# Later squares, later weight loads and one issuing engine in the prefix stage of a hybrid attention block

### What is the reference?

```python
def hybrid_layer(x, norm_gain, w_in, w_gate_up, b_gate, rel_bias, sinks, gla_norm_gain, w_out):
    h = rmsnorm(x, norm_gain)
    q_a, k_a, v_a, z_a, q_g, k_g, v_g, z_g, r_g = jnp.split(h @ w_in, idx, axis=-1)
    attn = sliding_window_attention(q_a, k_a, v_a, sinks, rel_bias) * jax.nn.silu(z_a)   # window 128
    gk = jax.nn.log_sigmoid(r_g @ w_gate_up + b_gate) / 16.0      # r_g: 16 ranks, gk: 4 heads x 64
    o = gla_chunked(q_g, k_g, v_g, gk)                            # state = decay * state + k^T v
    gla = rmsnorm(o, gla_norm_gain) * jax.nn.silu(z_g)
    return x + jnp.concatenate([attn, gla], axis=-1) @ w_out      # then a final rmsnorm
```

### What was edited?

Five edits, all in the start and in the loop over the pairs:

- ScalarE sums the squares of both tiles of the next pair after the log gate of this one, the second of them after the hi part of x and the copy of its keys; before, the first came ahead of the ranks, and the second right behind the log gate.
- In the iteration q = 2 the transposes of the ranks stand behind the first half of a state product, as in the later iterations; before, they stood ahead of it.
- In the last iteration VectorE makes the lo part of the ranks ahead of the own scan and of a split of weights.
- The first two weight pieces (512 KB each) and the first own tile of x (512 KB) are loaded in iteration 2; before, in iterations 0 and 1.
- The four pieces of the key weights are all issued by SyncE, the first one ahead of the first tile of x; before, three of them were issued by ScalarE.

```diff
@@ -461,14 +461,9 @@

         W_EARLY = [(g, kt) for g in (G_KVQG, G_V) for kt in range(0, KT, 2)]
         PIECES = [[], [], [], W_EARLY[0:2], W_EARLY[2:3], W_EARLY[3:4], W_EARLY[4:6], W_EARLY[6:8]]
-        LOADS = [W_EARLY[0:1], W_EARLY[1:2], [], W_EARLY[2:4]] + [W_EARLY[n:n + 1] for n in range(4, 8)]
+        LOADS = [[], [], W_EARLY[0:2], W_EARLY[2:4]] + [W_EARLY[n:n + 1] for n in range(4, 8)]
         OWN_SQUARES = (3, 5)
         WARM_UP = 24
-
-        def load_w_keys(eng, kt):
-            n = w_piece(G_KR, kt)
-            dst = w_raw[:, n, :, 0:KR] if n < 2 else x_raw[:, n - 2, 0:2 * KR].rearrange("p (k c) -> p k c", k=2)
-            eng.dma_start(dst, w_kr[n]).then_inc(w_loaded[n] if n < 2 else wkr_loaded[n - 2], 16)

         with nc.Block() as block:
             @block.sync
@@ -497,12 +492,19 @@

                 def load_w(g, kt):
                     n = w_piece(g, kt)
+                    if g == G_KR:
+                        dst = w_raw[:, n, :, 0:KR] if n < 2 else x_raw[:, n - 2, 0:2 * KR].rearrange("p (k c) -> p k c", k=2)
+                        sp.dma_start(dst, w_kr[n]).then_inc(w_loaded[n] if n < 2 else wkr_loaded[n - 2], 16)
+                        return
                     sp.wait_ge(w_lo, 2 * n - 2 if n >= 6 else split_count(G_KR, 2 * (n - 4) + 1))
                     sp.dma_start(w_raw[:, n % 2], w_groups[g - 1, kt // 2]).then_inc(w_loaded[n % 2], 16)

                 sp.dma_start(const[:], consts).then_inc(const_loaded, 16)
+                load_w(G_KR, 0)
                 load_xt_halves(0)
-                load_w_keys(sp, 4)
+                load_w(G_KR, 2)
+                load_w(G_KR, 4)
+                load_w(G_KR, 6)
                 load_xt_halves(1)
                 load_xt(2)
                 load_xt(3)
@@ -516,7 +518,7 @@
                 load_x(4)
                 load_x(5)
                 for q in range(PAIRS):
-                    if q in (1, 4):
+                    if q in (2, 4):
                         load_x_own(q // 4)
                     if q >= 1 and 2 * q + 6 < STEPS:
                         load_xt(2 * q + 6)
@@ -720,9 +722,6 @@

             @block.scalar
             def _(act):
-                load_w_keys(act, 0)
-                load_w_keys(act, 2)
-                load_w_keys(act, 6)
                 nc.scalar.preload_act_table_set("natural_log_exp_and_others")

                 def xt_part_hi(i):
@@ -845,21 +844,20 @@
                         log_gate(0)
                     for g, kt in PIECES[q][0:1] if q == PAIRS - 1 else PIECES[q]:
                         split_hi(act, g, range(kt, kt + 2))
-                    if q < PAIRS - 1:
-                        square_x(2 * q + 2)
                     if 2 * q + 4 < STEPS:
                         xt_part_hi(2 * q + 4)
                     ranks_hi(q)
                     if q + 1 < PAIRS:
                         keys_out(2 * q + 2)
                     log_gate(q)
-                    if q + 1 < PAIRS:
-                        square_x(2 * q + 3)
                     if 2 * q + 5 < STEPS:
                         xt_part_hi(2 * q + 5)
+                    if q + 1 < PAIRS:
+                        square_x(2 * q + 2)
                     x_part_hi(2 * q + 1)
                     if q + 1 < PAIRS:
                         keys_out(2 * q + 3)
+                        square_x(2 * q + 3)
                     if q in OWN_SQUARES:
                         square_x(OWN_SQUARES.index(q))
                     if q == PAIRS - 2:
@@ -1221,10 +1219,12 @@
                     weighted_keys(q - 1)
                     if q == PAIRS - 1:
                         log_sigmoid(0)
+                        ranks_lo(q)
                         own_scan()
                     for g, kt in PIECES[q][0:1] if q == PAIRS - 1 else PIECES[q]:
                         split_lo(dve, g, range(kt, kt + 2))
-                    ranks_lo(q)
+                    if q < PAIRS - 1:
+                        ranks_lo(q)
                     if 2 * q + 4 < STEPS:
                         xt_part_lo(2 * q + 4)
                     x_part_hi(2 * q)
@@ -1795,10 +1795,8 @@
                 keys_gates(7)
                 decay_transposes(1)
                 for q in range(2, PAIRS):
-                    if q == 2:
-                        r_transposes(q)
                     state_product(q - 1, 0, (0,))
-                    if 2 < q < PAIRS - 1:
+                    if q < PAIRS - 1:
                         r_transposes(q)
                     state_product(q - 1, 0, (1,))
                     if q == PAIRS - 1:
```

### Where does the old version spend its time?

How to read it: one execution, slowest core, us unless ns; L and a number is a source line. 1 busy time by engine, 2 the same in 40 slices (tenths; PEclk the granted TensorE clock), 3 DMA queues, 4 the chain that set the end, 5 groups by cost and what they waited for, 6 DMA issues and landing times.

```text
span 233.3 us, 4900 instructions; the slowest of 8 cores (227.3 to 233.3 us)
## 1 busy us (share of the span) xinstructions
PE 213.8 (92%) x1452; PEld 194.7 (83%) x1452; DVE 163.4 (70%) x289; ACT 147.7 (63%) x299; POOL 66.3 (28%) x103
## 2 busy tenths in 40 slices
PE   3599988589999999998899999999999999999990
PEld 3499988589999999997879979989986776888890
DVE  4382765388997979976776866679996949746532
ACT  2465677376796869874474465567649995936421
POOL 4001514254566545953000000400001135232110
PEclk9859999979999999999999999999999999999998
DMA  5988999745766953350022369735633412394022
GB/s 61 291 259 248 313 277 300 275 105 178 229 212 232 307 150 132 96 177 1 1 90 93 111 168 194 249 101 162 188 96 90 139 44 65 117 265 190 0 90 90
DMA packets 13161, 37.24 MB, mean 160 GB/s; under 512 B 1352, under 2 KB 4304, under 8 KB 13136
## 3 DMA queue, kind: packets, MB, share of 16 engines
q1 hardware_dynamic: 12304, 35.91, 50.1%
q10 hardware_dynamic: 832, 1.03, 1.8%
HBM read 35.87 MB, written 1.06 MB: 158 GB/s over the span
## 4 chain that ended last, share of the span: by engine, by line
PE 73%; DMA 10%; DVE 5%; ACT 5%; issue 4%; POOLq 0%; ACTq 0%; SPq 0%; DVEq 0%
PE acc L1590 22%; PE acc L1520 14%; PE m_bank L1569 12%; DMA x_raw<-x 5%; PE acc L1700 5%; PE m_bank L1520 4%; DMA w_raw<-w_kr 3%; PE m_bank L1634 2%; PE m_bank L1617 2%; DMA w_raw<-w_groups 2%; PE m_bank L1717 2%; PE sfx L1736 2%; DVE w_slot L456 1%; PE sfx L1765 1%; PE acc L1765 1%
## 5 line engine op out<-in xcount | busy, mean ns | idle before, releaser
L1590 PE MATMUL acc<-w_slot,xt_own 128*128 128x512 f32 x192 | 47.7, 398 | 0.0
L1569 PE MATMUL m_bank<-kw_s,x_s 128*128 128x256 f32 x336 | 45.0, 290 | 0.8 <-DVE kw_s L1168 0.8
L1569 PEld LDWEIGHTS m_bank<-kw_s,x_s 128*128 128x128 f32 x336 | 42.8, 197 | 1.2 <-issue 0.9
L456 DVE SCALAR_TENSOR_TENSOR w_slot<-w_raw,const,w_slot 128x512 fp32r<-128x512 f32 x48 | 34.8, 769 | 11.5 <-ACT w_slot L446 11.5
L1590 PEld LDWEIGHTS acc<-w_slot,xt_own 128*128 128x128 f32 x192 | 35.0, 188 | 8.0 <-issue 0.8
L446 ACT ACTIVATE w_slot<-w_raw,const 128x512 fp32r<-128x512 f32 x46 | 30.3, 715 | 15.6 <-DMA w_raw<-w_groups 15.6
L1520 PE MATMUL acc<-wkr,xt_s 128*128 128x272 f32 x240 | 32.0, 290 | 0.0
L1520 PEld LDWEIGHTS acc<-wkr,xt_s 128*128 128x128 f32 x240 | 30.7, 188 | 0.0
L599 POOL TENSOR_SCALAR ms<-ss 128x1 f32<-128x1 f32 x16 | 7.1, 443 | 50.2 <-ACT junk L751 49.8
L1082 DVE TENSOR_TENSOR xt_s<-xt_raw,xt_s 128x1024 fp32r<-128x1024 f32 x13 | 15.8, 1218 | 7.3 <-ACT xt_s L733 7.2
L1102 DVE TENSOR_TENSOR x_s<-x_raw,x_s 128x1024 fp32r<-128x1024 f32 x14 | 17.2, 1225 | 1.3 <-ACT x_s L775 0.5
(11 more groups left out here) (196 smaller groups left out, 358.4 us busy)
## 6 DMA issues: line engine op xcount, KB each, us to landing
w_raw<-w_groups SPq DMA_DIRECT2D x28, 512.0 KB, 4.0
xt_raw<-xt SPq DMA_DIRECT2D x14, 512.0 KB, 7.0
x_raw<-x SPq DMA_DIRECT2D x14, 512.0 KB, 5.3
xt_raw<-xt_first SPq DMA_DIRECT2D x4, 256.0 KB, 9.0
x_own<-x SPq DMA_DIRECT2D x2, 512.0 KB, 8.8
bias<-bias_lines SPq DMA_DIRECT2D x1, 1024.0 KB, 9.5
y_flat<-x SPq DMA_DIRECT2D x1, 1024.0 KB, 7.7
out<-probs_t SPq DMA_DIRECT2D x2, 320.0 KB, 2.3
```

Of the source, the lines that this page charges most:

```text
L456: nc.vector.scalar_tensor_tensor(out=w_home(g)[:, 1, kt, :], in0=w_raw_at(g, kt), scalar=w_gain(g, kt), in1=w_home(g)[:, 0, kt, :].bitcast ...
L1569: last = nc.tensor.matmul(m_bank[kt // 2][:, kt % 2 * GKW:kt % 2 * GKW + GKW], x_s[:, s, a, kt * P:(kt + 1) * P], kw_s[:, w, s, :], start= ...
L1590: last = nc.tensor.matmul(acc[b][:, :], src, w_home(g)[:, w, kt, :], start=(kt == 0 and n == 0), stop=(kt == KT - 1 and n == 2))
```

### How long did it take before?

| | |
|---|---|
| median of 3 executions | 236.62 us (235.8 to 250.11) |
| profiled execution | 235.09 us |
| its span on the slowest core (core 3) | 233.3 us; the cores: 227.3 to 233.3 us |
| granted TensorE clock of the cores | 0.975 to 0.991 |
| TensorE matmuls busy | 213.8 us, 92% of the span |
| VectorE, ScalarE, GpSimd busy | 163.4, 147.7, 66.3 us |
| chain that ended last | PE 73%, DMA 10%, DVE 5%, ACT 5% |
| DMA | 37.24 MB, mean 160 GB/s |

### What did the forecast say?

TensorE, its matmuls filling 92% of the span, was taken as the bound, so only its waits could be won. The terms -1.8 - 0.3 - 0.3 + 0.6 + 0.4 = -1.4 us gave 235.2 us, range 232.8 to 238.0.

### Did it help?

The edit cost 0.72% of the run time.

Over 20 executions of each, the changed kernel took a median of 238.09 us (the kernel before 236.17 us). The ratio of the two is 1.0072, 95% interval 1.005 to 1.0094: slower by 0.7%, about 1.7 us. The forecast was 235.2 us, that is faster by 0.6%, so the sign was missed, and the median lies just above the range. Medians are compared within one comparison, as they differ a little from chip to chip.

A forecast was written before the change was run, and what follows sets the result against it.

The forecast's parts named there:

- the charge for the later squares: Pair loop: ScalarE ends each iteration one square (1.2 us) later; charged 0.6 us over the loop, late key decays included.
- The way to the other side: Pair loop: later squares make the rank chain outlast the 12.7 us iteration by about 0.8 us in each of four; 238 us.
- a chain that uses up its 3 us of room: GpSimd, second square to scaled ranks: some 4 us long, over 3 us to spare before the transposes; later square uses all.
- The wait of 1.8 us in iteration 2: TensorE waits for the lo part of the ranks behind ScalarE's late first square; all 1.8 us should go.
- The 2.3 us wait for the scaled ranks: TensorE in iteration 2: mostly stays, as the weighted keys come about when the scaled ranks do; 0.3 us taken off.
- The start: First weights' 2.9 us wait may shrink by 1 to 2 us, but x's sixth tile is still awaited; 0.3 us gain kept.
- The last iteration: Earlier lo part removes 0.8 us of wait, but the suffix sums come about 0.4 us later; a loss of 0.4 us.

### Why was the prediction wrong?

The main cause of the measured outcome is the new place of the two squares on ScalarE. With them alone put back in the changed kernel, the time was 0.9956 of the kernel before; with them alone moved in the kernel before, it was 1.0100. The change as a whole was 1.0072. Everything else in it together is at most a small gain (the interval of the 0.9956 ends at 0.9991), which this one edit more than takes back.

Below, the length of an iteration is the distance on TensorE from one set of transposes of the suffix sums (the mark) to the next, as the mean of the eight cores of one profiled execution.

**The step that failed** is the charge for the later squares, with which ScalarE ends each iteration one square (1.2 us) later: 0.6 us over the whole loop. Iterations 3 to 6 took 51.24 us before and 53.75 us after, 2.5 us more, and the runs in both directions repeat that: 51.16 us with the squares put back, 53.50 us with nothing but the squares moved. The mechanism was named, as a chain on GpSimd that loses its room and as late key decays, but it was sized too small. The excess of 1.9 us is larger than the gain of 1.4 us that was forecast. The way to the other side that was named with it gave 238 us, from a chain of the ranks longer than an iteration in each of four. The measured time is near that, but by luck: on core 4 GpSimd stands idle for 6.9 us ahead of the chain that begins at 66.6 us and for 6.5 us ahead of the next, so the chain is not longer than the iteration, and the larger waits are for the weighted keys.

How the charge comes about is seen at the turn from iteration 3 to 4. Before, ScalarE had one square of the next pair between the log gate and the end of its iteration; after, it has two. In iterations 3 and 5 the square of an own tile comes behind them, before and after. The exponentials of the key decays (`e_w`) stand next in its program, and the weighted keys of the state product hang on them. Timeline before, core 3:

```profile
67.56 1.04 ACT L751 ACTIVATE junk<-x_own 128x1024 bf16<-128x1024 f32 x1
67.65 0.60 PE L1554 MATMUL sfx<-ident,since 128*128 128x128 f32 x4
68.61 0.63 ACT L839 ACTIVATE e_w<-sfx 128x256 f32<-128x256 f32 x2
69.27 0.88 DVE L1157 SCALAR_TENSOR_TENSOR kx<-kx,rr,e_w 128x256 f32<-128x256 f32 x2
70.47 0.76 DVE L1168 TENSOR_TENSOR kw_s<-kx,kw_s 128x256 fp32r<-128x256 f32 x2
71.51 1.60 PE L1569 MATMUL m_bank<-kw_s,x_s 128*128 128x256 f32 x12
```

The same place after, core 4:

```profile
67.60 1.05 ACT L750 ACTIVATE junk<-x_raw 128x1024 bf16<-128x1024 f32 x1
67.62 0.60 PE L1554 MATMUL sfx<-ident,since 128*128 128x128 f32 x4
68.83 1.06 ACT L750 ACTIVATE junk<-x_own 128x1024 bf16<-128x1024 f32 x1
69.89 0.64 ACT L838 ACTIVATE e_w<-sfx 128x256 f32<-128x256 f32 x2
70.35 0.88 DVE L1155 SCALAR_TENSOR_TENSOR kx<-kx,rr,e_w 128x256 f32<-128x256 f32 x2 [1.19 <-ACT e_w L838]
71.59 0.75 DVE L1166 TENSOR_TENSOR kw_s<-kx,kw_s 128x256 fp32r<-128x256 f32 x2
72.26 1.66 PE L1569 MATMUL m_bank<-kw_s,x_s 128*128 128x256 f32 x12 [0.65 <-DVE kw_s L1166]
```

The suffix sums are transposed at the same time (67.65 and 67.62 us), but ScalarE begins the exponentials at 69.89 instead of 68.61 us, and the weighted keys and the state product follow. That is 0.65 us of wait in iteration 4 and again in iteration 6 (0.55 to 0.65 us on all eight cores, none before). With the own square moved behind these exponentials, both waits were gone, and iteration 4 went from 13.55 to 12.84 us; iteration 6 went only from 13.94 to 13.67 us, as a wait of 0.6 us for the scaled ranks came up behind it. The time of that kernel did not fall (ratio 1.0086), so what this part of the charge is worth in the time is not shown.

The second part of the charge runs over GpSimd. Both squares of a pair now come close together, so the chain of the second tile starts when that of the first ends. After, iteration 2 to 3, core 4:

```profile
53.77 1.06 POOL L604 TENSOR_TENSOR rstd<-ms,neg_half 128x1 f32<-128x1 f32 x1 [0.48 <-POOL ms L601]
55.58 0.68 POOL L619 TENSOR_SCALAR r_s<-kx,rstd 128x48 f32<-128x48 f32 x1
56.87 0.76 POOL L604 TENSOR_TENSOR rstd<-ms,neg_half 128x1 f32<-128x1 f32 x1
58.24 1.49 POOL L619 TENSOR_SCALAR r_s<-kx,rstd 128x48 f32<-128x48 f32 x1
59.98 0.41 PE L1533 MATMUL g_bank<-ident,r_s 128*128 128x128 f32 x2 [0.46 <-POOL r_s L619]
```

TensorE waits 0.46 us for these ranks in iteration 3 (0.46 to 0.61 us on four of the eight cores, no listed wait on the others). In iteration 5 they come 0.25 us early. The forecast of a chain that uses up its 3 us of room was right; that any variation then becomes a wait was not priced. Both parts together, the waits that the profile lists in iterations 3 to 6, come to 1.5 us in the mean of the cores; the other 1.0 us of the 2.5 has no listed wait, and its cause stays open. It goes with the squares all the same: it is gone where they are put back. The same two operations of GpSimd take very different times in one profile: `rstd` 0.56 and 1.40 us, `r_s` 0.40 and 1.49 us. The Trainium skill (SBUF — State Buffer, section "Who interferes with whom") says that a VectorE instruction with two inputs in SBUF contends with a GpSimd instruction that reads SBUF, since its second input comes through an interface that the two engines share. The trace agrees as far as it goes: the `rstd` of 1.40 us at 66.97 us falls in with two subtractions of VectorE on two SBUF tiles, at 66.75 and 67.87 us, of 1.2 us each, and the `r_s` of 0.40 us at 69.11 us has no such instruction beside it. No run took them apart.

**The wait of 1.8 us in iteration 2**, for the lo part of the ranks, went, as said. But it was read off the slowest core alone: of the others one waited 1.5 us, one 1.1, one 0.5, and four hardly or not at all, 0.6 us in the mean. The mean over the cores of what iteration 2 won is 1.3 us, not the 2.1 that the forecast summed, and the wait is only half of it. In the profile before, all eight cores fell to the lower of TensorE's two clock levels in this iteration; after, four did, and took 13.6 us, the other four 12.1 us. So some 0.7 us of the 1.3 (an estimate: four of eight cores, 1.5 us each) are from fewer cores at the lower clock, which the forecast did not have and which differs from kernel to kernel (three to six of eight cores in the five other kernels with the new order of TensorE in this iteration). Late squares, late loads and half a state product between the transposes of the ranks and the gates were all said to remove the wait. The third was misread: before, a whole one stood there (24 matmuls), and the change leaves half of it (12), so it covers less. The late squares alone were enough; with them put back, the rest of the change was enough too, the late loads in it, and no run separates the loads from the moved transposes. With the squares put back iteration 2 took 13.0 us, with the loads put back 12.7 us, with nothing but the squares moved 13.1 us, against 14.2 us before; the differences among the three are of the size that the clock makes. The late squares, which cost 2.5 us later, bought nothing here that the rest of the change did not bring already.

**The 2.3 us wait for the scaled ranks** in iteration 2 was said to stay for the greater part, with 0.3 us taken off. It stayed whole and changed its name: with the ranks behind the state product, TensorE waits 2.6 us for the weighted keys at the same point. The forecast's 0.3 us were not there.

**The start** was to win 0.3 us, since a later tile, the sixth of x, is waited for in any case. The first product did come 1.1 us earlier (8.87 against 9.98 us in the mean of the cores), and most of it was given back at that tile: on the slowest core after, TensorE stands 1.94 us for it at 29.37 us. In the profile of the changed kernel nothing was left at the first mark (38.08 against 37.84 us), while the three other kernels with the new start that ran on one chip had 36.9 to 37.0 us there, against 37.9 us with the old start on that chip. So the start wins something between nothing and 0.9 us.

**The last iteration** was to lose 0.4 us, because VectorE takes the own scan and the split after the lo part of the ranks. It lost 0.34 us (15.40 to 15.74), and with the lo part put back the 0.34 us were gone. This step came out in size. What it left out is the longer wait for the suffix sums (2.1 us for 0.55), behind which some cores fell to the lower clock; the last section has the counts.

In marks and means, then: start +0.2, iteration 2 -1.3, iterations 3 to 6 +2.5, iteration 7 +0.3, the part behind +0.4, in all +2.1 us, against +1.7 us by the ratio.

### What carries over to other kernels?

When work on an engine is moved behind something urgent, count what stands behind it in the same engine's program, up to the next result that the bottleneck waits for. A move of 1.2 us costs the engine nothing in an average, but here the exponentials came 1.3 us later behind their mark and the state product 0.8 us later: the slack was 0.5 us (worked out from the two timelines above), and the rest was paid. Before a wait is removed in two ways, find out whether one of them is free: here the cheap edits removed it, and the costly one was not needed. And read a wait on all cores before it goes into a sum: the 1.8 us of the slowest core were 0.6 us in the mean.

### What did the runs show of the hardware?

A wait of TensorE of 2 us and more was followed, on some cores and not on others, by matmuls at the lower of its two clock levels (1.2 instead of 2.4 GHz). In the changed kernel with the squares put back, all eight cores waited 2.1 us for the last suffix sums. Core 2 at that wait, with its windows (busy time and count of matmuls, granted clock, share of the DMA engines, GB/s):

```profile
117.82 0.63 PE L1555 MATMUL sfx<-ident,since 128*128 128x128 f32 x4 [2.09 <-DVE since L1138]
118.20 4.58 PE L1591 MATMUL acc<-w_slot,xt_own 128*128 128x512 f32 x12
...
116.00:120.00 4.00, 2.18 (x10) 0.85 0.12 44
120.00:124.00 4.00, 4.00 (x20) 0.72 0.38 131
124.00:128.00 4.00, 4.00 (x36) 1.00 0.17 30
```

Core 1 of the same execution:

```profile
115.05 0.63 PE L1555 MATMUL sfx<-ident,since 128*128 128x128 f32 x4 [2.09 <-DVE since L1138]
115.43 3.03 PE L1591 MATMUL acc<-w_slot,xt_own 128*128 128x512 f32 x12
...
114.00:118.00 4.00, 2.95 (x15) 1.00 0.02 4
118.00:122.00 4.00, 4.00 (x34) 1.00 0.38 131
```

Twelve matmuls took 4.58 us on the one and 3.03 us on the other, so the same wait costs 1.5 us more where the clock falls. In the profiles of the four kernels with the early lo part of the ranks, which have the wait of 2.1 us, 9 of 32 cores fell (one in the changed kernel, five with the squares put back, three with the own square later, none with the loads put back); in the four with 0.55 us, none of 32. The Trainium skill (TensorE: Matmul & The Clock Gate, section "Part 1: The HAM clock gate") says that a monitor of the engine's activity sets the clock, and that its beat is not tied to the kernel's; that core 1 and core 2 differ after the same wait agrees with it. The wait of 2.6 us in iteration 2 does the same: four of the eight cores after fell and took 13.6 us for that iteration, the other four 12.1 us, and over the six kernels with this wait 30 of 48 cores fell. So a wait that shrinks from 2.1 to 0.5 us is worth more than the difference in a part of the cases, and one that only changes its name keeps this price. That the early lo part of the ranks brings this risk shows in the records alone; in the times it could not be resolved.
